# A hybrid decoder layer on eight cores: four projection banks, later steps for the retention core, overlapped seams

## The edit

- Projections go round four banks (0 to 3); the scores move from bank 3 to bank 5, so the second update waits for the mask that reads them.
- For a retention core in a full period, scores, updates and outputs come one projection later; VectorE's mask and ScalarE's casts move accordingly. Periods of three or four projections keep their steps.
- The first unit is (0, R, 0) instead of (0, G, 0); scans, middle subtraction and exponentials of head 0 are made during it. Of the first three weight loads, two are issued at the last of the norms instead of one.
- First seam: TensorE and VectorE signal their end without waiting for the others; the first three merged tiles, residuals and gains are loaded during the last mixer unit; the load of `w_xo` (slot 1) moves from the mixer's end behind the first five tail tiles.
- Second seam: the feed-forward input of the first block is loaded ahead of the seam, and 8 of its 32 rows of the up projection run among the last transposes, in banks 4 and 5. Buffers are laid out so that what is written early overlaps nothing that is live.

```diff
-        us += [(h, "G", 0), (h, "R", 0), (h, "G", 4), (h, "G", 1), (h, "R", 1)]
+        us += [(h, "R", 0), (h, "G", 0)] if h == 0 else [(h, "G", 0), (h, "R", 0)]
+        us += [(h, "G", 4), (h, "G", 1), (h, "R", 1)]
...
     def pl(c):
-        return PLACE[c] % 3
+        return PLACE[c] % 4
...
         def scores_R():
-            if last is not None:
-                pe.wait_ge(*d_AT(last))
+            free(5)
             pe.wait_ge(*a_qkT(u))
...
         def update(hf):
             if a == "G":
                 pe.wait_ge(*d_T(u))
             if hf:
-                free(5)
+                pe.wait_ge(*d_AT(u))
             pe.wait_ge(*a_v(u, hf))
...
-    SLOTS = {6: (0, 1, 2, 3, 5, 6), 9: (0, 2, 2, 3, 4, 5, 6, 6, 7)}
+    SLOTS = {"G": (0, 1, 2, 3, 5, 6), "R": (0, 2, 3, 4, 6, 7), "s": (0, 2, 2, 3, 4, 5, 6, 6, 7)}
...
                 qkT()
-                mine = [lambda: cast(1), lambda: cast(2), lambda: cast(3), cast_next]
+                mine = [lambda: None, lambda: cast(1), lambda: cast(2), lambda: cast(3), cast_next]
...
-            pre = [turn, mask]
-            mid = [lambda: state(0), lambda: state(1), lambda: None, lambda: (after(0) if w[1] == "R" else None),
-                   lambda: None if w[1] == "R" else after(0), lambda: after(1)]
             if w[1] == "R":
-                mid += [lambda: merge(0), lambda: merge(1)]
+                pre = [turn]
+                mid = [mask, lambda: state(0), lambda: state(1), lambda: None, lambda: after(0), lambda: after(1)]
+            else:
+                pre = [turn, mask]
+                mid = [lambda: state(0), lambda: state(1), lambda: None, lambda: None, lambda: after(0), lambda: after(1)]
...
+            if u == FIRST:
+                scans(dve, 0, range(3 * n, min(3 * n + 3, 17)))
...
-            if n in (3, 10, 18):
-                load_w(pool, (3, 10, 18).index(n))
-        midcum(pool, 0)
+            if n == 9:
+                load_w(pool, 1)
+            if n == 18:
+                load_w(pool, 0)
+                load_w(pool, 2)
...
         pool.wait_ge(*p_c(*_chunks_of(UNITS[-1])[-1]))
-        load_w(pool, 12)
+        for hf in range(2):
+            pool.wait_ge(*st_kv[hf]("MV", 1))
+        load_kv(pool, 0)
         pool_period(pool, None, UNITS[-1])
...
-        load_kv(0)
+        tiles("h", MORD[:5], lambda t: None)
         pool.dma_start(out=t2.Vp[:], in_=omv.ap().rearrange("(c p) n -> p c n", p=128)).then_inc(*ld_v.dma("all"))
         for r in range(NZ):
             pool.memset(t2.Zq[r][:], 0.0).then_inc(*g_t.up("zq0", r))
-        tiles("h", MORD[:5], lambda t: None)
+        load_w(pool, 12)
         for n in range(1, NKV):
-            load_kv(n)
+            load_kv(pool, n)
...
+            if u is None:
...
+                load_m(sp, MORD[0])
+                load_m(sp, MORD[1])
...
         merged_t(MORD[0])
         merged_t(MORD[1])
+        for c in CHUNKS[-4:]:
+            pe.wait_ge(*drained(c))
+        pe.wait_ge(*d_AT(last))
         mo(MORD[0])
         merged_t(MORD[2])
         mo(MORD[1])
+        phase.others(pe, "pe", 1)
...
-        for t in xo_order(3):
-            norm_t("f", t)
+        norm_t("f", fs[0])
+        norm_t("f", fs[1])
+        pe.wait_ge(*ld_h(0))
...
+        up_pe(pe, 0, 0)
+        up_pe(pe, 0, 1)
+        norm_t("f", fs[2])
+        up_pe(pe, 0, 2)
...
-        phase.end(pe, "pe", 1)
+        phase.done(pe, "pe", 1)
```

More of the change, by code:

```diff
@@ L81, in end @@
                 engine.wait_ge(*self.of[o](n))
+    def end(self, engine, e, n):
+        self.done(engine, e, n)
+        self.others(engine, e, n)
 def _units():
@@ L304, in emit @@
         UP0 = ms([128, 3, 8, 512], BF16)
-        t3.DN = ms([128, 7, 4, D], BF16)
+        t3.hT = ms([128, 4, 8, 128], BF16)
+        t3.DN = [ms([128, 4, D], BF16) for _ in range(5)]
         t3.uT = ms([128, 32, 512], BF16)
-        t3.hT = ms([128, 4, 8, 128], BF16)
+        t3.sq = [ms([128, 512], BF16) for _ in range(2)]
+        t3.DN += [ms([128, 4, D], BF16) for _ in range(2)]
         t3.x = [ms([128, D], F32) for _ in range(3)]
@@ L426, in gal_of, with k_seqs, v_seqs, tn @@
         return gal_rows(j, n)[:, 0:512] if j < 4 else gal_rows(j, n)[:, 512:640]
+    TILES = [(b, i) for b in range(5) for i in range(ntile(b))]
+    ST = (4, 0)
+    MORD = [ST] + TILES[:16]
+    FORD = TILES[:15] + [ST, (3, 3)]
+    SEQ_K = [(0, 1, 2), (3, 4, 5), (6, 7), ()]
+    SEQ_V = [[(0, 1, 2), (3, 4, 5), (6, 7), ()], [(8, 9, 10, 11), (12, 13, 14, 15), (), ()]]
+    def k_seqs(b, i):
+        return [8 * b + j for j in SEQ_K[i]] if b < 2 else []
+    def v_seqs(b, i):
+        return SEQ_V[b - 2][i] if b >= 2 else ()
+    def tn(t):
+        return 4 * t[0] + t[1]
     def pe_chunk(pe, c):
         n = PLACE[c]
-        b = n % 3
-        if n >= 3:
-            pe.wait_ge(*drained(CHUNKS[n - 3]))
+        b = n % 4
+        if n >= 4:
+            pe.wait_ge(*drained(CHUNKS[n - 4]))
         t = c[0]
@@ L513, in scores_R @@
         def scores_R():
-            if last is not None:
-                pe.wait_ge(*d_AT(last))
+            free(5)
             pe.wait_ge(*a_qkT(u))
             for i in range(4):
-                mm = pe.matmul(out=bank(3)[:, i * 128:(i + 1) * 128], lhsT=m.qkT[:, i, 128:256], rhs=m.qkT[:, i, 0:128], start=True, stop=True)
+                mm = pe.matmul(out=bank(5)[:, i * 128:(i + 1) * 128], lhsT=m.qkT[:, i, 128:256], rhs=m.qkT[:, i, 0:128], start=True, stop=True)
             mm.then_inc(*p_S.up(u))
@@ L561, in turn_s @@
             kk = m.s_ke if a == "G" else m.s_kT
-            pe.wait_ge(*d_AT(last))
-            pe.matmul(out=bank(3)[:, 0:128].rearrange("p (j c) -> p j c", j=NSB), lhsT=kk[:], rhs=zq(), start=True, stop=True).then_inc(*p_S.up(u))
+            pe.matmul(out=bank(5)[:, 0:128].rearrange("p (j c) -> p j c", j=NSB), lhsT=kk[:], rhs=zq(), start=True, stop=True).then_inc(*p_S.up(u))
         def pair(p):
@@ L635, in pe_mixer @@
                 k += 1
[L636 removed]
+                while done < len(steps) and (k == nc_ or (nc_ == 8 and slots[done] < k) or (nc_ < 8 and done < k * len(steps) / nc_)):
                     steps[done]()
@@ L818, in act_period @@
         if u is not None:
-            if u[1:] == ("R", 0):
+            if u[1:] == ("R", 0) and u[0]:
                 expcum(act, (u[0], "G", 4))
@@ L963, in mask @@
             prev = before_same(w)
-            bk = bank(3)
+            bk = bank(5)
             dve.wait_ge(*p_S(w))
@@ L1213, in pool_period, with load_m, load_r @@
             gain(1)
+        if u == FIRST:
+            midcum(pool, 0)
         if u is not None and u[1:] == ("R", 3) and u[0] < 3:
             midcum(pool, u[0] + 1)
+    def load_m(sp, t):
+        n = MORD.index(t)
+        if n >= 2:
+            sp.wait_ge(*p_tr("m", *MORD[n - 2]))
+        sp.dma_start(out=t2.m[n % 2][:], in_=mscr.ap()[tn(t)]).then_inc(*ld_m[n % 2].dma(t))
+    def load_r(sp, t):
+        n = tn(t)
+        if n >= 8:
+            sp.wait_ge(*st_x[n % 8](n - 8))
+            sp.wait_ge(*a_xn("f", *TILES[n - 8]))
+        sp.dma_start(out=t2.x[n % 8][:], in_=xin(n)).then_inc(*ld_r[n % 8].dma(t))
     def sp_mixer(sp):
@@ L1283, in sp_mixer @@
             h, a, b = w
+            if u is None:
+                sp.wait_ge(*p_c(*_chunks_of(w)[-1]))
+                sp.wait_ge(*p_c("z", 3, 4))
+                sp.wait_ge(*a_eb((3, "G", 3), 1))
+                for hf in range(2):
+                    sp.wait_ge(*st_kv[hf]("MV", 1))
+                sp.wait_ge(*st_m[2]((3, "R", 4)))
+                sp.wait_ge(*st_m[0]((3, "R", 0)))
+                load_m(sp, MORD[0])
+                load_m(sp, MORD[1])
+                sp.dma_start(out=t2.gpost["g_post_mix"][:], in_=row(gvec["g_post_mix"], 0, D)).then_inc(*ld_t.dma("mix"))
+                sp.dma_start(out=t2.xs[:], in_=xin(16)).then_inc(*ld_xs.dma("all"))
+                load_r(sp, (0, 0))
             if b == 4:
@@ L1513, in pe_tail @@
         pe.wait_ge(*ld_w[2](10))
+        last = UNITS[-1]
+        for hf in range(2):
+            pe.wait_ge(*out_read(last, hf))
         merged_t(MORD[0])
         merged_t(MORD[1])
+        for c in CHUNKS[-4:]:
+            pe.wait_ge(*drained(c))
+        pe.wait_ge(*d_AT(last))
         mo(MORD[0])
@@ L1876, in dve_tail @@
             if b == 3:
-                post("f", fs[-1])
-                for t in fs:
-                    norm_t("f", t)
-    def pool_tail(pool):
[L1882 to L1887, removed]
+                norm_t("f", fs[0])
+                norm_t("f", fs[1])
+                up_dve(dve, 0, 0)
+                post("f", fs[4])
+                up_dve(dve, 0, 1)
+                norm_t("f", fs[2])
+                up_dve(dve, 0, 2)
+                up_dve(dve, 0, 3)
+                norm_t("f", fs[3])
+                up_dve(dve, 0, 4)
+                up_dve(dve, 0, 5)
+                norm_t("f", fs[4])
+                up_dve(dve, 0, 6)
+                up_dve(dve, 0, 7)
```

(100 more changed lines are left out.)

110 lines of the change are left out of this document (62 added, 48 removed).

## What the kernel has to compute

```python
def layer(x, ...):
    m, s_gla, s_ret = mixer_block(rmsnorm(x, g_pre_mix), ...)
    x = x + rmsnorm(m, g_post_mix)
    x = x + rmsnorm(cross_attn(rmsnorm(x, g_pre_xa), mem_k, mem_v, w_xq, w_xo), g_post_xa)
    hf = rmsnorm(x, g_pre_ffn)
    x = x + rmsnorm(jnp.square(jax.nn.relu(hf @ w_up)) @ w_down, g_post_ffn)

def mixer_block(h, ...):
    z = h @ w_in          # GLA q, k, v, gate; retention q, k, v, gate; two merge gates
    # per head, chunkwise: o = tril(q k^T) v + q S ;  S = decay * S + k^T v
    o_g = rmsnorm(gla(...)) * silu(gr)          # decay per channel, from a scan of log alpha
    o_r = groupnorm(retention(rotary(...))) * silu(rg)
    return (sigmoid(gate_a) * o_g + sigmoid(gate_b) * o_r) @ w_mix_out, ...
```

## Where the time went without the edit

| | before |
|---|---|
| time, median of 3 (lowest to highest) | 1840.34 us (1838.9 to 1946.2) |
| profiled execution: time, span of its slowest core | 1839.98 us, 1838.4 us |
| busy: TensorE, VectorE, ScalarE, GpSimd | 80%, 44%, 34%, 26% |
| first projection of a unit (L454) in the chain that ended last | 114.27 us |
| first mixer output projection (L1404) in that chain | 901.48 us |
| first feed-forward matmul (L2039) | 1355.15 us |

### Its profile

The page is one execution under the profiler, slowest core; times in us unless marked ns, Lnnn a source line. Parts: engine busy times, 40 slices in busy tenths (PEclk is TensorE's granted clock), DMA queues, the critical chain, the costliest instruction groups (busy, mean ns, idle before and its releaser), DMA issues.

```text
span 1838.4 us, 28820 instructions; the slowest of 8 cores (1823.5 to 1838.4 us)
## 1 busy us (share of the span) xinstructions
PE 1477.7 (80%) x8940; PEld 806.8 (44%) x8940; DVE 812.1 (44%) x1605; ACT 622.2 (34%) x1220; POOL 480.2 (26%) x685
## 2 busy tenths in 40 slices
PE   2488897889778977997586777777459999999997
PEld 1245454445444544554243434433224444545453
DVE  2346566655666567656144444533123041313140
ACT  2434343434333343433235354433312031213030
POOL 1122233222423243323334334350410201110102
PEclk8679899999999999998788889887779999999999
DMA  8742226122602252348740816395699201111100
GB/s 186 186 92 74 68 66 107 41 75 83 109 25 87 94 80 44 118 103 139 199 97 22 167 59 106 113 142 111 108 210 157 69 23 53 57 41 47 63 24 35
DMA packets 105771, 169.13 MB, mean 92 GB/s; under 512 B 7636, under 2 KB 59860, under 8 KB 105624
## 3 DMA queue, kind: packets, MB, share of 16 engines
q0 software_dynamic: 36496, 61.94, 22.1%
q1 hardware_dynamic: 69128, 105.36, 17.9%
HBM read 182.54 MB, written 46.66 MB: 125 GB/s over the span
## 4 chain that ended last, share of the span: by engine, by line
PE 58%; DVE 11%; issue 9%; DMA 9%; ACT 6%; POOL 4%; POOLq 1%; DVEq 1%; SPq 1%; ACTq 0%; another core or an unknown queue 0%
PE ps L454 15%; PE ps L2039 13%; PE ps L2051 13%; PE ps L1404 4%; DMA t<-xp 2%; PE ps L459 2%; DMA xscr<-t 2%; PE ps L1434 2%; ACT t L719 2%; DVE t L993 1%; DVE t L881 1%; PE ps L1389 1%; DMA t<-mscr 1%; PE ps L585 1%; DVE t L921 1%
## 5 line engine op out<-in xcount | busy, mean ns | idle before, releaser
L454 PE MATMUL ps<-t 128*128 128x256 bf16 (+1 forms) x2720 | 459.1, 322 | 14.4 <-DVE t L933 6.4
L454 PEld LDWEIGHTS ps<-t 128*128 128x128 bf16 x2720 | 263.6, 100 | 174.8 <-issue 52.0
L2039 PE MATMUL ps<-t 128*128 128x384 bf16 (+1 forms) x1280 | 237.8, 349 | 20.4 <-DMA t<-hscr 20.4
L2051 PE MATMUL ps<-t 128*128 128x512 bf16 x1088 | 235.8, 379 | 1.8 <-DMA t<-w_dn 1.8
L1121 POOL TENSOR_SCALAR t<-t 128x1 f32<-128x1 f32 (+1 forms) x140 | 29.2, 209 | 690.0 <-ACT t L2072 398.4
L2039 PEld LDWEIGHTS ps<-t 128*128 128x128 bf16 x1280 | 125.6, 98 | 132.1 <-issue 22.9
L2051 PEld LDWEIGHTS ps<-t 128*128 128x128 bf16 x1088 | 106.5, 98 | 130.0 <-issue 2.2
L2085 DVE SCALAR_TENSOR_TENSOR t<-ps,t 128x384 bf16<-128x384 f32 (+1 forms) x160 | 97.4, 610 | 146.6 <-ACT t L2067 146.6
L1175 POOL TENSOR_TENSOR t<-t 128x512 f32<-128x512 f32 x64 | 82.3, 1287 | 305.4 <-DVE t L935 305.2
L786 ACT ACTIVATE t<-ps 128x512 f32<-128x512 f32 x136 | 80.5, 592 | 205.7 <-PE ps L454 202.5
L2067 ACT ACTIVATE t<-ps 128x384 bf16<-128x384 f32 (+1 forms) x160 | 85.3, 533 | 177.4 <-PE ps L2039 150.4
(11 more groups left out here) (161 smaller groups left out, 1908.2 us busy)
## 6 DMA issues: line engine op xcount, KB each, us to landing
t<-xp SPq DMA_DIRECT2D x32, 512.0 KB, 6.4
t<-w_inh POOLq DMA_DIRECT2D x8, 2048.0 KB, 18.5
xscr<-t SPq DMA_DIRECT2D x17, 512.0 KB, 5.6
t<-xscr SPq DMA_DIRECT2D x17, 512.0 KB, 3.8
t<-sgla SPq DMA_DIRECT2D x16, 512.0 KB, 8.0
oglas<-t SPq DMA_DIRECT2D x16, 512.0 KB, 3.0
t<-sret SPq DMA_DIRECT2D x16, 512.0 KB, 8.1
orets<-t SPq DMA_DIRECT2D x16, 512.0 KB, 3.0
```

The source lines that it names most:

```text
L454: mm = pe.matmul(out=bank(b)[:, off:off + w], lhsT=m.hT[:, k, c0 + i * 128:c0 + (i + 1) * 128], rhs=sl[:, k, w0:w0 + w], start=(k == 0), s ...
L2039: mm = pe.matmul(out=bank(r % 4)[:, 0:nt].rearrange("p (i t) -> p i t", i=T), lhsT=w[:, k, (f % 4) * 128:(f % 4) * 128 + 128], rhs=t3.hT[: ...
L2051: mm = pe.matmul(out=PSD[2 + n % 2][:, hf * 512:(hf + 1) * 512], lhsT=t3.uT[:, f, i * 128:(i + 1) * 128], rhs=w_dn_piece(f // 4)[:, f % 4, ...
```

## Expected

TensorE, busy 80% of the span, was taken to set the end, with DMA binding up to 100 us. Gains of 20, 20, 10 and 10 us sum to 60; forecast 1782 us, range 1750 to 1812.

## Measured

About level: a run takes 0.39% less time than it did.

The changed kernel takes 1831.97 us (median of 6, 1828.14 to 1836.25), the kernel before 1839.7 us in the runs beside it: a ratio of 0.9961 with a 95% interval of 0.9946 to 0.9976. That is 7.7 us, where 58 were forecast. The profiled execution took 1836.25 us with a span of 1834.7 us on its slowest core; its eight cores end between 1812.4 and 1834.7 us (before: 1823.5 to 1838.4).

A forecast was written before the change was run, and what follows sets the result against it.

The forecast's parts named there:

- the four terms: Waits of TensorE removed at the start (20 us), mixer (20), first seam (10) and second seam (10): 60 us in sum.
- The start: Up to 114 us: one 2 MB weight load less (11.6 us) and a first unit without scans; 20 us gain.
- the second seam: Eight feed-forward rows (14 us) run early where TensorE idles; the down projection then waits for weights; 10 us gain.
- the mixer's net term: Retention core steps: more distance and a fourth projection bank remove waits, against the second update's mask wait; 20 us net gain.
- One projection more of distance: Mixer, periods with eight projections only: covers part of each 2.7 us wait; no separate size given.
- The shared bank: Mixer: scores and second update both use bank 5, so the update waits for the mask; cost not sized separately.
- The first seam: Early loading of merged tiles saves some 25 us; query projections still wait for late output weights; 10 us remain.
- The counter-case: Mixer: mask wait costs all 32 prompt cores 2.7 us, 86 lost against 60, ending near 1865 us; slower by over 2%: 0.04.

## Looking back

### Why the prediction was wrong

A gain of 58 us was forecast (the four terms add up to 60) and 7.7 us came. The main cause lies in the mixer, forecast as 20 us of gain: it lost 8.6. There the second update of a core now waits for VectorE's mask, since scores and update share a bank, 25.1 us in 16 waits. With the mask made ahead of the gate in the periods of samples, and nothing else altered, the cores ended 12.4 us earlier (ratio to the kernel before 0.9866 instead of 0.9961). The start and the second seam fell short too, with 10.6 of 20 us and 1.4 of 10.

A second wait that the change makes itself was foreseen: the query projections wait 19.1 us for the attention's output weights, whose load was put behind the first five tiles while the wait for it stayed. It was in the sum, but it need not have been in the kernel: with only the wait moved to the first reader of the weights, the cores ended 14.4 us earlier (0.9847). With both edits, four of the eight cores, those at the clock of the other runs, ended 28.5 us earlier. So the two waits take back most of what the change earns.

The step that failed is the mixer's net term, the waits that distance and a fourth bank would remove, with the mask's wait left without a number. From the second block of head 0 to the end of the mixer's projections it took 707.6 us before and 716.2 after; even with the mask made early it took 703.3, a gain of 4.3 us and not 20.
- One projection more of distance was to cover part of each of the scores' waits for ScalarE's copy, 2.7 us on the average of 13 (35.0 us). Only three of the 13 stand in periods with eight projections, where one head follows another, and they are 6.7 us each; the others, 1.3 to 2.3 us, stand in shorter periods, which keep their places, or behind the last unit. Distance shortens the three by 1.7 us each (from 6.7 to 5.0 with three banks, from 8.4 to 6.7 with four), and the fourth bank lengthens them by as much, so they are 6.7 us before and after. That TensorE comes to the scores sooner because it waits for no drained bank is the likely reason, and is argued, not shown.
- The shared bank was named as a cost but not subtracted in numbers. The waits for a drained bank that the fourth bank took away were 7.5 us in two heads; the wait for the mask that came was 15.1 us. With three banks and the scores back in a bank of their own, the later steps kept, the cores ended 11.0 us earlier than with the change (1812.8 against 1823.8), and the mixer from head 0's third block on took 653.3 instead of 660.8 us. With four banks and the mask early it took 651.2; three banks with the early mask were not run, so what the fourth bank is worth then is not shown.
- Just behind the start the mixer also loses in one place: from the second to the third block of head 0 it takes 55.5 us instead of 47.9, and the early mask gives back 3.0 of that. Of the other 4.6 us the traces of the slowest cores show 2.4 as a longer wait of TensorE ahead of the samples' first output (3.56 us instead of 1.16). Behind it the granted clock was 0.50 from 149.0 to 155.5 us, where the same steps before had 1.00, and sixteen matmuls took 3.59 us instead of 1.92. Why that wait is longer stays open: no run put the old order of the first two units back.

The Trainium skill, in "Perfetto Trace Analysis" under "Optimizing Tensor Performance", says that independent groups of matmuls should rotate through different banks so that draining one overlaps with the next. The traces agree as far as the waits for a drained bank go (7.5 us in two heads, then none). Here the fourth bank was taken from the scores, and sharing theirs cost more (15.1 us).

The start was forecast at 20 us, and 10.6 came. One weight load less ahead of it was put at 11.6 us, from its bytes at 173 GB/s; the first projection came 8.4 us earlier. That the first unit needs no scans was to bring the rest, and brought 2.2: before, TensorE waited 5.2 us for what hangs on them ahead of the first unit's fourth projection, and now it waits 3.45 us behind the first unit for a copy of ScalarE's. No run undoes one of the two alone, so how the 10.6 us divide is read from the traces and not tested.

The first seam was forecast at 10 us net, some 25 saved by loading the merged tiles early and 15 lost to the late output weights, and gave 6.9 (75.3 to 68.4 us from the mixer's last projection to the first query projection). The mechanism was right and the sizes nearly so: with the wait for the weights moved to their first reader the same stretch took 51.7 us, so the early loads save 23.6 us and the wait took back 16.7.

The second seam was forecast at 10 us with the reason that the down projection would wait for its weights. It does, 18.2 us instead of 1.8, and the gain was 1.4 us. Without the eight early rows the seam took 153.8 us, with them 153.9: they bring nothing, since the last weights that TensorE waits for are there 69 us after their issue, which stayed behind the seam. The DMA share in the stretch is 1.06 and falls to 0.96 where TensorE stands still, so it is the transfers that are waited for. So the term failed by its size: the foreseen wait took back nearly all of the 14 us of rows. The Trainium skill, "Trainium Kernel Development and Optimization", "Key Constraints", says that DMAs issued from several engines run on the same 16 DMA engines and interleave; in the trace they are full (1.06, then 0.96) from the issue of the weights on, and no run moved other transfers out of that stretch.

The counter-case, the mask's wait costing all 32 cores of the prompt 2.7 us, was half right: the wait came 16 times and was at most 2.8 us, 25.1 us in all, and it did not outweigh the other gains.

### What to carry to other kernels

Read waits one by one before pricing them: of 13 waits with an average of 2.7 us, three of 6.7 us were the ones that the new places shortened. When a change moves a load, move the wait for it to the first instruction that reads the data: the same load, waited for one stage too early, cost 16.7 us of TensorE's time here. When two steps are to share a buffer, price the new wait as the old one is priced, from the place that the releasing instruction has in its own engine's order; one instruction made ahead of the gate instead of behind it was worth 12 us. And work put ahead of a barrier bought nothing here, because what follows waits for loads that are issued behind it.

### What the runs showed of the hardware

The granted clock of TensorE fell to half where the engine stood still inside a seam: in the hole from 1395 to 1414 us it was 0.50 of full speed (1.2 of 2.4 GHz), behind a stretch at 0.98. A group of four matmuls that came between the waits took 1.87 us there, where sixteen took 3.62 us just before. So a wait cost more than its length; the mixer shows the same on a small scale, where the clock was 0.50 for 6.5 us behind a wait of 3.56 us, and at the same steps of the kernel before 1.00 behind a wait of 1.16 us. The busy time there, the first line after and the second before (stretch and length, busy time of TensorE, of its weight loads, of VectorE, ScalarE and GpSimd with the number of instructions, then the granted clock, the DMA share and GB/s):

```profile
149.00:155.50 6.50, 6.37 (x28) 3.29 (x29) 2.27 (x6) 1.29 (x2) 0.00 (x0) 0.50 0.22 81
159.00:164.00 5.00, 4.87 (x34) 2.84 (x35) 3.27 (x8) 1.65 (x2) 0.00 (x0) 1.00 0.25 88
```

The feed-forward block behind the seams takes the same time in all eight profiled kernels: 369.1 us from the second block's first row to the end.
